# The area of the keys by tokens as a further panel buffer, and the scratch tensors that leave it

## What was changed

The area `tmp` becomes a further buffer, which joins at panel 89, released by the state product s2; the two joins behind it move from panels 91 and 92 to 92 and 93, and the last three by one panel each. What lay in `late34` has to fit elsewhere: the squares of the memory use `A4` alone, two pieces at a time, so that ScalarE's third and fourth squares wait for VectorE's first and second sums; the squares of h and its normalised copy fill `A4`, and the small tensors move to `chain`.

```diff
-JOINS += [used_before("w0") + RING + n for n in (2, 3)] + [used_before("w3") + RING + n for n in (3, 4)]
+JOINS += [used_before("w0") + RING + n for n in (2, 3)] + [used_before("s2") + RING + 3]
+JOINS += [used_before("w3") + RING + n for n in (4, 5)]
-JOINS += [AT_PANEL["mix"][-1] + 16, AT_PANEL["xv"][3] + 17, AT_PANEL["xv"][3] + 18]
+JOINS += [AT_PANEL["mix"][-1] + 17, AT_PANEL["xv"][3] + 18, AT_PANEL["xv"][3] + 19]
...
-        late34 = vecs[:, 3:5, :, :].rearrange("p a b c -> p (a b c)")
-        x_squares = mem_squares = cut(late34, 0, KD * S, KD)
+        x_squares = cut(vecs[:, 3:5, :, :].rearrange("p a b c -> p (a b c)"), 0, KD * S, KD)
+        mem_squares = cut(flat(A4), 0, KD // 2 * S, KD // 2)
...
-        h_sq, hn2 = cut(late34, 0, 1024, KD), cut(late34, 1024, 1024, KD)
-        sil = late34[:, 2048:2560].rearrange("p (b n) -> p b n", b=2)
-        h_own, res = late34[:, 2560:3072], late34[:, 3072:3584]
-        h_sums = cut(late34, 3584, 2 * CH, 2)
+        h_sq, hn2 = cut(flat(A4), 0, 1024, KD), cut(flat(A4), 1024, 1024, KD)
...
+        sil, h_own, res = cut(chf, KF * CH, 2 * FT * CH, 2), chf[:, 3328:3840], chf[:, 3840:4352]
+        h_sums = cut(chf, 4352, 2 * CH, 2)
...
-                (A2f[:, 0:PW], step_done(f"w{NCH - 1}")), (MTf[:, PW:2 * PW], step_done(f"u{NCH - 1}")), (gf, used("mix")),
+                (flat(tmp), step_done(f"s{NCH - 2}")), (A2f[:, 0:PW], step_done(f"w{NCH - 1}")), (MTf[:, PW:2 * PW], step_done(f"u{NCH - 1}")), (gf, used("mix")),
...
             act.wait_ge(s["mem_in"], 16)
             for j in range(4):
-                go(mem_squares[:, 4 * j:4 * j + 4, :], memn[:, 4 * j:4 * j + 4, :], ACT.Square).then_inc(s["mem_sq"], 1)
+                if j >= 2:
+                    act.wait_ge(s["mem_sum"], j - 1)
+                go(mem_squares[:, j % 2 * 4:j % 2 * 4 + 4, :], memn[:, 4 * j:4 * j + 4, :], ACT.Square).then_inc(s["mem_sq"], 1)
             for n in range(2):
                 act.wait_ge(s["gated_turned"], n + 1)
                 copy(gates[:, KD + 8 * n:KD + 8 * n + 8, :], split(bank(f"gated{n}")[:, :], 8)).then_inc(s["mix_ready"], 1)
...
-                n = squares.shape[1] // dst.shape[1]
+                n = KD // dst.shape[1]
                 for j in range(dst.shape[1]):
                     dve.wait_ge(sq, j + 1)
-                    part = squares[:, n * j:n * j + n, :].rearrange("p k t -> p t k")
+                    k0 = n * j % squares.shape[1]
+                    part = squares[:, k0:k0 + n, :].rearrange("p k t -> p t k")
```

## The computation

```python
for l in range(DEPTH):
    hn = rms_norm(h, norm_mix[l])
    q, k, v, p_rwkv, gates = jnp.split(hn @ w_in[l], [...], axis=-1)
    o_att = window_sink_attention(rope(rms_norm(q)), rope(rms_norm(k)), v, att_sinks[l]) @ w_att_o[l]
    o_rwkv = rwkv7_time_mix(p_rwkv, ...) @ w_rwkv_o[l]      # a scan over time
    g_att, g_rwkv = jnp.split(jax.nn.sigmoid(gates), 2, axis=-1)
    h = h + (g_att * o_att + g_rwkv * o_rwkv) @ w_mix_out[l]
    h = h + memory_cross_attention(rms_norm(h), rms_norm(mem), ...)
    h = h + (silu(gate) * up) @ w_ffn_out[l]                # gate, up = split(rms_norm(h) @ w_ffn_in[l])
```

## Where the time went without the edit

| | |
|---|---|
| time, median of 3 runs | 815.16 us |
| the profiled execution: its own time, its span | 814.81 us, 812.8 us |
| spans of the 8 cores | 807.8 to 812.8 us |
| TensorE matmul busy, share of the span | 703.3 us, 87% |
| VectorE and ScalarE busy | 237.2 us, 168.0 us |
| queue of the panels | 246.14 MB, 92.1% of the time of 16 DMA engines |
| ScalarE squares of the memory (L1278), four from 377.83 us | 3.90 us in all |
| issue to landing of a panel, issues of 345 to 360 us | 10.7 to 12.1 us |
| the same, issues of 400 to 420 us | 32.1 to 36.7 us |
| the same, issues of 480 to 500 us | 12.8 to 18.6 us |

### Profiler output for the unedited kernel

How to read it: one execution, slowest core, us unless ns; L and a number is a source line. 1 busy time by engine, 2 the same in 40 slices (tenths; PEclk the granted TensorE clock), 3 DMA queues, 4 the chain that set the end, 5 groups by cost and what they waited for, 6 DMA issues and landing times.

```text
span 812.8 us, 13654 instructions; the slowest of 8 cores (807.8 to 812.8 us)
## 1 busy us (share of the span) xinstructions
PE 703.3 (87%) x6062; PEld 391.5 (48%) x6062; DVE 237.2 (29%) x364; ACT 168.0 (21%) x279; POOL 48.0 (6%) x46
## 2 busy tenths in 40 slices
PE   5999999999999999979999999997666676756665
PEld 3877778545555665653348695442221222212121
DVE  3748946955413332114450331200000000000000
ACT  4474745031422111012110112210000000000000
POOL 0354422000000000000000000000000000000000
PEclk9999999999999999999999999999999999999999
DMA  9986666999699999999999999999999999999995
GB/s 268 339 249 173 178 180 192 309 333 297 185 308 308 331 337 344 337 308 318 343 344 345 335 332 347 342 344 329 341 342 345 337 339 342 342 343 331 345 350 191
DMA packets 44538, 249.97 MB, mean 308 GB/s; under 512 B 3968, under 2 KB 4096, under 8 KB 17984
## 3 DMA queue, kind: packets, MB, share of 16 engines
q1 hardware_dynamic: 43888, 246.14, 92.1%
q0 software_dynamic: 448, 2.88, 1.0%
q10 hardware_dynamic: 144, 0.08, 0.0%
HBM read 248.83 MB, written 0.26 MB: 306 GB/s over the span
## 4 chain that ended last, share of the span: by engine, by line
PE 59%; DMA 34%; DVE 4%; issue 1%; ACT 1%; SPq 0%; ACTq 0%; DVEq 0%
DMA ring<-in_panels 13%; PE st L513 12%; PE st L534 9%; PE st L473 7%; PE mb L561 7%; DMA ring<-in_out_panels 4%; DMA MTT<-in_panels 4%; DMA hn<-in_panels 4%; DMA kT<-in_panels 4%; DMA vecs<-in_out_panels 4%; PE st L953 4%; PE st L590 3%; PE st L592 2%; PE st L591 2%; PE st L705 2%
## 5 line engine op out<-in xcount | busy, mean ns | idle before, releaser
L534 PE MATMUL st<-ring,vecs 128*64 128x512 f32 x328 | 78.6, 606 | 31.1 <-DMA ring<-in_panels 31.1
L1742 DVE TENSOR_TENSOR chain<-st,vecs 128x256 f32<-128x256 f32 x11 | 4.7, 425 | 226.7 <-ACT vecs L1350 226.7
L513 PE MATMUL st<-ring,hn 128*64 128x512 f32 x248 | 67.4, 601 | 0.0
L534 PEld LDWEIGHTS st<-ring,vecs 128*64 128x64 f32 x328 | 22.7, 137 | 80.1 <-issue 47.7
L1040 ACT ACTIVATE by_tokens<-st,rs 128x512 f32<-128x512 f32 x23 | 15.8, 687 | 191.4 <-PE st L534 191.4
L473 PE MATMUL st<-hn,ring 128*128 128x256 f32 (+1 forms) x256 | 46.6, 345 | 9.6 <-DMA ring<-in_panels 8.8
L590 PE MATMUL st<-whi,xhi 128*128 128x512 f32 x128 | 51.3, 400 | 2.3 <-DVE wlo L1408 1.8
L592 PE MATMUL st<-wlo,xhi 128*128 128x512 f32 x128 | 49.9, 390 | 0.0
L591 PE MATMUL st<-whi,xlo 128*128 128x512 f32 x128 | 49.9, 390 | 0.0
L1079 ACT ACTIVATE whi<-ring 128x512 fp32r<-128x512 f32 x64 | 40.1, 631 | 43.2 <-PE st L592 41.5
L473 PEld LDWEIGHTS st<-hn,ring 128*128 128x128 f32 x256 | 40.9, 200 | 14.8 <-DMA ring<-in_panels 8.8
(11 more groups left out here) (363 smaller groups left out, 1026.0 us busy)
## 6 DMA issues: line engine op xcount, KB each, us to landing
ring<-in_panels SPq DMA_DIRECT2D x130, 1024.0 KB, 16.9
vecs<-in_panels SPq DMA_DIRECT2D x25, 1024.0 KB, 30.4
MTT<-in_panels SPq DMA_DIRECT2D x15, 1024.0 KB, 32.2
kT<-in_panels SPq DMA_DIRECT2D x10, 1024.0 KB, 26.0
vT<-in_panels SPq DMA_DIRECT2D x10, 1024.0 KB, 27.8
hn<-in_panels SPq DMA_DIRECT2D x10, 1024.0 KB, 33.5
ring<-in_out_panels SPq DMA_DIRECT2D x9, 1024.0 KB, 33.9
chain<-in_panels SPq DMA_DIRECT2D x5, 1024.0 KB, 12.3
```

Source lines behind the costliest of these rows:

```text
L513: last = mm(b[q, :], tokens(k), w[n][:, k % KW * NC:(k % KW + 1) * NC], start=k == 0, stop=k == kd - 1)
L534: last = mm(b[halves[k % 2], :], tokens(k), w[:, k % KW * NC:(k % KW + 1) * NC], start=k < 2, stop=k >= kd - 2)
```

## Measured

Run time went up by 1.7%.

With the change the kernel takes 830.28 us (median of 4 runs, 827.62 to 832.19) against 815.26 us before (4 runs, 813.35 to 827.24). The ratio is 1.0173, with a 95% interval of 1.0146 to 1.0199: slower by 1.7%, where 813.7 us was predicted. The cores of the profiled execution show that the loss isn't spread evenly.

What follows compares the result with a forecast made beforehand. From about 530 us the panels' transfers were taken to set the end, with TensorE partly idle. 815.16 us minus 1.8 for the buffer plus 0.3 for the lag gave 813.7 us, range 810.5 to 816.5 us.

Steps and rivals of the forecast that it cites:

- The gain of the buffer: At 340 to 370 us, one more 1 MB panel issued ahead of SyncE's gap wins back 1.8 of 3.1 us lost.
- The first mix matmuls: Ahead of the mix product, ScalarE's copy waits behind the squares until 395.2 us, making these matmuls some 5 us late.
- This lag: From the mix product on, the 5 us delay narrows the thin spot at 480 to 500 us; charged 0.3 us.
- TensorE catches up in its idle time: Behind 530 us, TensorE's idle time was to absorb the some 5 us by which the mix matmuls come late.
- The prediction's reserve: After the late mix matmuls, queued transfers take over 20 us to land, keeping DMA engines fed; 12.8 us at 480 to 500 us.
- The strongest way to the other side: Through the cross attention, buffers come free 5 us later and the queue thins: about 818 us; slower by over 0.3% had chance 0.15.

## Looking back

### Why the prediction was wrong

The main cause of the measured outcome: the new waits put ScalarE's two copies of the gated values behind its last two squares of the memory, so that TensorE waits 4.58 us ahead of the mix product; behind that wait, in many executions, one or more pairs of cores are held at a granted clock of 0.81 (between the levels of 1.2 and 2.4 GHz) for some 160 us, in a part of the kernel in which TensorE sets the pace; the slowest core of the profiled execution ended 14.4 us later than the same core before. With the two copies put ahead of the two squares, and all else of the change kept, the kernel took 814.88 us against 816.66 us (ratio 0.9981, interval 0.9968 to 0.9993), and 1 of 12 executions had such a pair. With the wait alone put into the kernel before, 9 of 12 had one and the median was 833.87 us, where the kernel before had one in 1 of 29.

Whether an execution gets such a pair varies from one to the next, so the size of the median is partly luck: all four runs of the result had one, while in 13 later runs of the same changed kernel 5 had one, and their median was 816.65 us against 815.85 us of the kernel before.

Point by point:

- The gain of the buffer was said to be 1.8 us, from 3.1 us of transfer time lost at 340 to 370 us (how 1.8 came out of the 2.2 left for the last two stretches wasn't worked out). The size was right: with the copies first the kernel gains 0.19% of 816.66 us, 1.6 us (0.6 to 2.6). The place fits but isn't proved: over these 30 us the eight cores move 322 GB/s on average in the changed kernel and 302 before, which is 0.62 MB or 1.8 us of transfer time, but the kernel with the wait and without the buffer moved 316 GB/s in its one trace, so a part of the rise may be scatter between executions.
- The first mix matmuls were said to come some 5 us late. The wait is there, 4.58 us of idle time on every core, but it was placed too late: VectorE's sums were taken to start at 390.39 us as before, while on core 6 they start at 387.10 us, because the work ahead of them comes earlier. So the mix product starts 2.4 us later than before on average, and 1.5 and 0.1 us later on cores 6 and 7, the slow pair.
- This lag was charged at 0.3 us, to be absorbed in the idle time behind 530 us. At a full clock that holds, within the noise: the wait alone costs 0.13% (from -0.05 to 0.32%), and the whole change, in the 8 of 13 executions without a low pair, has a ratio of 0.9989 (0.9974 to 1.0004), and the 0.9982 of the forecast lies within that interval.
- The step that failed is "TensorE catches up in its idle time": it took the clock as given. In core 6 of the profiled execution TensorE runs at 0.81 from about 401 to 560 us, which is 0.19 x 159 = 30 us of work lost. The prediction's reserve was the queue of transfers, over 20 us deep at 400 us but only 12.8 us at its thinnest, at 480 to 500 us. It was used up: at 490 to 520 us the DMA engines were busy for shares of 0.63, 0.28 and 0.33, 17.6 us idle in all, and the core ended at 825.6 us, against 811.2 us before.
- The strongest way to the other side was named by its route (the lag isn't absorbed, the queue runs thin in the cross attention), but sized at 818 us from the 5 us of the wait alone. The measured 830.28 us is that route with the clock in it.

The fall to half clock (0.50), which begins within the wait and lasts some 7 us on all cores, is not the loss: the six cores with that alone end at 806.6 to 812.2 us. The page "TensorE: Matmul & The Clock Gate" of the Trainium skill has a further limit in "Seeing it yourself": a peak-current limiter that holds a die at 13/16 of the clock when three of its cores run dense matmuls, while that load lasts. By its level the trace agrees, 13/16 being 0.8125 and the granted clock 0.81. By its reach it doesn't: in the profiled execution one pair of cores of a die is taken, while the other pair computes the same matmuls at 1.00; the pair comes back to 1.00 at about 560 us with TensorE still busy; and in 44 of 45 executions of the kernel before on one chip no core's mean clock is under 0.97. The measurements decide here, and no run shows that current is the reason.

What stays open is what about the wait sets off the 0.81. The idleness as such isn't needed: with TensorE kept multiplying constants through the wait (0.35 us idle) 5 of 6 executions still had a pair at 0.81, beside 5 of 13 of the whole change and 0 of 16 of the kernel before, though these multiplications may set it off themselves. A mix product that starts later than before isn't needed either: in that kernel's profiled execution the slow pair started it 1.6 us earlier than the same cores before. And the wait isn't the only thing that sets it off: on another chip the kernel before had low pairs in 12 of 17 executions, and in the changed kernel two pairs fell to 0.81 there at 274 and 367 us, ahead of the wait. A filling with lighter matmuls, or a late start on some cores only, wasn't tried.

### What to carry to other kernels

A wait that is put into an in-order engine holds up everything behind it: look at what stands next in that engine's program, and put the urgent copies ahead of work that waits. When a scratch area is halved, the ping-pong waits are the price, and the order of the instructions decides who pays. Where TensorE is the bottleneck with little queue behind it, a wait of a few microseconds can also change how often the clock falls, so compare the clocks and spans of each core and count executions, before a median is explained.

### What the runs showed of the hardware

The low clock begins and ends on both cores of a pair together. These are short stretches of core 6 of the changed kernel, then of its core 7:

```profile
400.00:401.00 1.00, 1.00 (x6) 0.31 (x4) 0.00 (x0) 0.00 (x0) 0.00 (x0) 1.00 1.05 360
401.00:402.00 1.00, 1.00 (x6) 0.34 (x4) 0.00 (x0) 0.19 (x1) 0.00 (x0) 0.84 0.96 336
...
559.00:561.00 2.00, 2.00 (x12) 0.65 (x10) 0.00 (x0) 0.00 (x0) 0.00 (x0) 0.85 1.04 352
```

```profile
400.00:401.00 1.00, 1.00 (x20) 0.62 (x18) 0.00 (x0) 0.00 (x0) 0.00 (x0) 1.00 0.95 319
401.00:402.00 1.00, 1.00 (x8) 0.36 (x5) 0.00 (x0) 0.00 (x0) 0.00 (x0) 0.88 0.90 328
...
559.00:561.00 2.00, 2.00 (x10) 0.64 (x8) 0.00 (x0) 0.00 (x0) 0.00 (x0) 0.83 1.01 348
```

- In the changed kernel cores 6 and 7 go from 1.00 to 0.81 within the same microsecond, 401 to 402 us, although their mix products start at 392.45 and 390.07 us, and both come back between 559 and 561 us, with TensorE busy before and after. In the four profiled executions with low pairs, five pairs on two chips, such a stretch lasted 159 to 163 us, wherever it began (274 to 405 us).
- How often it comes differed between two chips: the kernel before had a low pair in 1 of 45 executions on one chip and in 12 of 17 on another, where it was also slower with all cores at a full clock (821.98 to 823.92 us against 814.23 to 819.58 us).
- A low pair need not cost time: with the copies first, one execution had cores 0 and 1 at 0.956 and 0.958 and took 816.40 us, against a median of 814.88 us. Where in its span the clock was low isn't recorded, so whether TensorE had slack there isn't known.
